# Two row normalisations in halves, two weight splits moved to VectorE, and a shifted row schedule in a hybrid decoder block

**Profile.** How to read it: one execution, slowest core, us unless ns; L and a number is a source line. 1 busy time by engine, 2 the same in 40 slices (tenths; PEclk the granted TensorE clock), 3 DMA queues, 4 the chain that set the end, 5 groups by cost and what they waited for, 6 DMA issues and landing times.

```text
span 3893.4 us, 60822 instructions
## 1 busy us (share of the span) xinstructions
PE 3761.8 (97%) x24471; PEld 3476.3 (89%) x24471; DVE 2715.6 (70%) x3363; ACT 1381.5 (35%) x1966; POOL 1130.6 (29%) x595
## 2 busy tenths in 40 slices
PE   8999999999999999999999999999998989999997
PEld 8999999999988888888888899999998867778885
DVE  4544555455788765566555587888877978988889
ACT  5544444444323100000000344566663333434442
POOL 0000000001634444445442562211113434334442
PEclk9999999999999999999999999999999999999998
DMA  5345555554689999999999459999999999999996
GB/s 187 109 160 181 181 181 183 183 183 175 246 338 385 408 422 397 408 394 404 395 395 358 179 200 387 370 355 367 368 370 382 417 398 385 387 402 398 407 411 250
DMA packets 209849, 1236.87 MB, mean 318 GB/s; under 512 B 20176, under 2 KB 53536, under 8 KB 66336
## 3 DMA queue, kind: packets, MB, share of 16 engines
q1 hardware_dynamic: 124448, 659.65, 44.6%
q0 software_dynamic: 73728, 536.90, 33.7%
q10 hardware_dynamic: 11520, 38.28, 2.4%
HBM read 1196.48 MB, written 37.75 MB: 317 GB/s over the span
## 4 chain that ended last, share of the span: by engine, by line
PE 83%; DMA 10%; DVE 5%; issue 1%; ACT 1%; SPq 0%; ACTq 0%; DVEq 0%
PE dense_ps L908 23%; PE dense_ps L897 13%; PE dense_ps L899 13%; PE dense_ps L898 13%; PE dense_ps L1148 6%; DMA wbuf<-in_peer_v_dram 5%; PE dense_ps L940 3%; PE score_ps L1148 3%; DMA wbuf<-in_w_units_dram 2%; DMA row<-in_peer_v_dram,expert 2%; DVE h L1186 2%; PE oT_ps L1148 1%; PE o_ps L1148 1%; PE o_ps L1033 1%; PE score_ps L1105 1%; DVE w_lo L1232 1%
## 5 line engine op out<-in xcount | busy, mean ns | idle before, releaser
L1232 DVE TENSOR_TENSOR w_lo<-wbuf,w_hi_r 128x1024 fp32r<-128x1024 f32 x800 | 972.1, 1222 | 567.6 <-ACT w_hi_r L554 567.2
L554 ACT ACTIVATE w_hi_r<-wbuf 128x1024 fp32r<-128x1024 f32 x872 | 917.2, 1059 | 1147.3 <-PE dense_ps L899 606.2
L897 PE MATMUL dense_ps<-act_hi,w_hi_r 128*128 128x256 f32 x4128 | 1181.5, 286 | 29.9 <-DVE w_lo L1232 29.2
L898 PE MATMUL dense_ps<-act_lo,w_hi_r 128*128 128x256 f32 x4128 | 1171.2, 284 | 0.0
L899 PE MATMUL dense_ps<-act_hi,w_lo 128*128 128x256 f32 x4128 | 1171.0, 284 | 0.0
L897 PEld LDWEIGHTS dense_ps<-act_hi,w_hi_r 128*128 128x128 f32 x4128 | 795.5, 193 | 40.5 <-DVE w_lo L1232 30.9
L505 POOL DMA_INDIRECT row<-in_peer_v_dram,expert x256 | 505.9, 1976 | 1066.8 <-DVE h L1186 1019.5
L898 PEld LDWEIGHTS dense_ps<-act_lo,w_hi_r 128*128 128x128 f32 x4128 | 795.5, 193 | 0.0
L899 PEld LDWEIGHTS dense_ps<-act_hi,w_lo 128*128 128x128 f32 x4128 | 795.1, 193 | 0.0
L908 PE MATMUL dense_ps<-xT,wbuf 128*128 128x256 f32 x3136 | 689.4, 381 | 0.8 <-ACT xT L539 0.8
L908 PEld LDWEIGHTS dense_ps<-xT,wbuf 128*128 128x128 f32 x3136 | 595.3, 191 | 86.5 <-issue 5.3
(11 more groups left out here) (220 smaller groups left out, 4217.5 us busy)
## 6 DMA issues: line engine op xcount, KB each, us to landing
wbuf<-in_w_units_dram SPq DMA_DIRECT2D x456, 1024.0 KB
wbuf<-in_peer_v_dram SPq DMA_DIRECT2D x128, 1024.0 KB
act_spill<-stage ACTq DMA_DIRECT2D x64, 256.0 KB, 8.0
gate_spill<-gbuf ACTq DMA_DIRECT2D x8, 2048.0 KB, 11.6
e_act<-act_spill SPq DMA_DIRECT2D x32, 512.0 KB
e_gate<-gate_spill SPq DMA_DIRECT2D x32, 512.0 KB
cT<-in_x_dram SPq DMA_DIRECT2D x2, 2048.0 KB, 10.6
row<-in_peer_u_dram,expert POOLq DMA_INDIRECT x256
```

The costliest lines, as they stand in the source:

```text
L554: act.activation(w_hi[:, j, :], wbuf[n % 2][:, j, :], ACT.Copy).then_inc(w_hi_ready, 1)
L897: nc.tensor.matmul(out, w[0], x[0], start=opens, stop=False)
L898: nc.tensor.matmul(out, w[0], x[1], start=False, stop=False)
L1232: V.tensor_tensor(w_lo[n % 2][:, j, :], wbuf[n % 2][:, j, :], w_hi[:, j, :].bitcast(F32), ALU.subtract).then_inc(lo_by_dve, 1)
```

**Timings so far.**

- median of 3 runs: 3897.1 us (3895.18 to 3897.7)
- the profiled execution: 3895.18 us, span 3893.4 us
- busy share of the span: TensorE 97%, VectorE 70%, ScalarE 35%, GpSimd 29%
- chain that ended last: TensorE 83%, DMA 10%, VectorE 5%
- one split to the low part: VectorE 1222 ns (line 1232), GpSimd 2433 ns (line 496)
- one gathered row on VectorE: 2286 ns dot (line 1181), 2346 ns update (line 1186)
- bytes moved: 1236.87 MB, mean 318 GB/s

**Task.**

```python
z = h @ w_in
attn = sliding_window_sink_attention(q, k, v, sinks) @ w_attn_out
conv = (cb * causal_short_conv(cc * ch, conv_w)) @ w_conv_out
mixed = (gates[..., :D] * attn + gates[..., D:] * conv) @ w_o
h = layer_norm(ALPHA * h + mixed, ln1_g, ln1_b)
# peer_ffn
q = (h @ w_q).reshape(T, 8, 2, 128)
s = einsum('thpc,hpnc->thpn', q, sub_keys)
top_s, top_i = top_k(s, 16)            # then the best 16 of the 16x16 sums, for each head
expert, gate = ..., softmax(best_s)
act = gelu(einsum('cd,chkd->chk', h, u_tab[expert]))
y = einsum('chk,chkd->cd', gate * act, v_tab[expert])
h = layer_norm(ALPHA * h + y, ln2_g, ln2_b)
```

**Change tried.**

- The layer norm between W_o and the query units runs in two pieces of 1024 columns, not four of 512, and TensorE waits for a piece at every fourth pair of transposes, not at every second.
- TensorE starts the query product after all four copies and splits of a group of transposes; before, it waited for each split as it came to it.
- The low parts of U units 2 and 3 are written by VectorE, not GpSimd; three of the splits of U unit 2 stand between the instructions of the last `find_keys`.
- ScalarE evicts U unit 1 ahead of the exponential of the gates.
- Rows of the gather: W_o units 66, 70 and 72 take 3 each in place of 1, 2 and 1, and the fourth U unit takes 1 in place of 2; the V units take what is left.

```diff
--- before.py
+++ after.py
@@ -80,7 +80,7 @@
 
 def by_pool(n, j):
 
-    return U_PQ < n < UNITS or UNITS + U_PQ < n < N_U + 4
+    return U_PQ < n < UNITS or UNITS + U_PQ < n < N_U + 2
 
 
 HI, POOL_LO, DVE_LO = {}, {}, {}
@@ -99,14 +99,14 @@
         left = ALL_ROWS - ROWS_TO[N_V - 1]
         return left * min(m + 1, 62) // 62 - left * min(m, 62) // 62
     if j >= 0:
-        return 0 if j < 2 else 1 if j < 3 else 2 if j < G_FIRST + 32 else 3
+        return 0 if j < 2 else 1 if j < 4 else 2 if j < G_FIRST + 32 else 3
     if r < U_Q:
         return 5
     if r < U_GA:
         return 6
     if r < U_PQ - 2:
-        return 1 if r == U_OUT else 2 if r == U_OUT + 4 else 4 if r % 4 == 0 else 3
-    return 1 if r == U_PQ - 2 else 0
+        return 4 if r % 4 == 0 else 3
+    return 3 if r == U_PQ - 2 else 0
 
 
 ROWS_TO = {UNITS - 1: 0}
@@ -514,11 +514,11 @@
             pool.wait_ge(dense_ready, UNITS)
             for g in range(3, ROWS_TO[UNITS + U_PQ - 2] + 3):
                 gather(g)
-            for n in range(UNITS + U_PQ + 1, N_U + 4):
+            for n in range(UNITS + U_PQ + 1, N_U + 2):
                 low(n)
                 for g in range(ROWS_TO[n - 3] + 3, ROWS_TO[n - 2] + 3):
                     gather(g)
-            for g in range(ROWS_TO[N_U + 1] + 3, LATE_ROWS):
+            for g in range(ROWS_TO[N_U - 1] + 3, LATE_ROWS):
                 gather(g)
             pool.wait_ge(dense_ready, N_V)
             for g in range(LATE_ROWS, ALL_ROWS):
@@ -807,10 +807,11 @@
                     split_hi(n + 2, 2)
                 if not b:
                     move_transposes(2, 2)
-            act_unit(0)
+            for j in range(2):
+                act_unit(j)
             gate_exp(1)
 
-            for j in range(1, IDX_AT):
+            for j in range(2, IDX_AT):
                 act_unit(j)
             for t in range(TILES):
                 act.wait_ge(idx_ready, t + 1)
@@ -870,8 +871,8 @@
                         pe.wait_ge(tr_done, 16 + r - 2)
                     elif call != 2 and r >= 5:
                         pe.wait_ge(tr_lo, 8 * (call - call // 3) + r - 4)
-                    if call % 2 and r % 2 == 0:
-                        pe.wait_ge(h_ready, TILES * (4 * (call // 2) + r // 2 + 1))
+                    if call % 2 and r % 4 == 0:
+                        pe.wait_ge(h_ready, TILES * (call + r // 4))
                     for k in range(2):
                         for t in range(TILES):
                             last = nc.tensor.transpose(tr_ps(call, r)[:, k, t * P:(t + 1) * P],
@@ -898,7 +899,7 @@
                 nc.tensor.matmul(out, w[0], x[1], start=False, stop=False)
                 return nc.tensor.matmul(out, w[1], x[0], start=False, stop=closes)
 
-            def half_T(n, src, c, per=0, i=0, k0=0, k1=KT, used=1, opens=True, closes=True, split_at=None):
+            def half_T(n, src, c, per=0, i=0, k0=0, k1=KT, used=1, opens=True, closes=True):
 
                 for k in range(k0, k1):
                     j = 2 * c + k // 8
@@ -909,8 +910,6 @@
                                                 start=opens and k == 0, stop=closes and k == KT - 1)
                     if k % 8 == 0 and not plain(n):
                         split(n, j, per, i)
-                    if split_at is not None and k % 2 == 0:
-                        pe.wait_ge(tr_lo, split_at + k // 2 + 1)
                     if not plain(n):
                         last = passes(dense_ps[n % 4][:, c, :],
                                       (w_part(w_hi, n, k, j), w_part(w_lo[n % 2], n, k, j)),
@@ -1084,11 +1083,15 @@
                 acts = (act_hi, act_lo)
                 pe.wait_ge(dense_out, n)
                 transposes(2 * b + 1, hs[b], 0, 4)
+                pe.wait_ge(tr_done, 16 * b + 12)
+                pe.wait_ge(tr_lo, 8 * b + 12)
                 begin(n, 0, 0)
-                half_T(n, acts, 0, k1=8, split_at=8 * b + 8)
+                half_T(n, acts, 0, k1=8)
                 half_T(n, acts, 1, k1=8, used=0, opens=False)
                 transposes(2 * b + 1, hs[b], 4)
-                half_T(n, acts, 0, k0=8, used=2, closes=False, split_at=8 * b + 8)
+                pe.wait_ge(tr_done, 16 * b + 16)
+                pe.wait_ge(tr_lo, 8 * b + 16)
+                half_T(n, acts, 0, k0=8, used=2, closes=False)
                 half_T(n, acts, 1, k0=8)
                 for c in range(1, 8):
                     begin(n + c, 0, 0)
@@ -1431,7 +1434,7 @@
                     if c < 7:
                         split_lo(n + 1, 3)
                     split_lo(n + 2, 0)
-                    rows(n, 0, 2 if c < 6 else 1)
+                    rows(n, 0, 2)
                     if c % 2:
                         dve.wait_ge(out_step, 8 * b + c + 1 + START)
                         for t in range(TILES):
@@ -1439,29 +1442,27 @@
                                        ).then_inc(stats_step, 1)
                     split_lo(n + 2, 1)
                     split_lo(n + 2, 2)
-                    if c < 6:
-                        rows(n, 1, 2)
+                    rows(n, 1, 2)
 
                 for t in range(TILES):
                     dve.wait_ge(stats_step, 10 * b + 8)
                     V.bn_aggr(mv[:, t, :], bst[:, t, :, :].rearrange("p c s -> p (c s)")).then_inc(stats_step, 1)
                 dve.wait_ge(sd_ready, b + 1)
                 V.reciprocal(rstd[:, :], sd[:, :]).then_inc(ln_step, 1)
-                dve.wait_ge(ln_step, 9 * b + 1)
+                dve.wait_ge(ln_step, 5 * b + 1)
                 dve.wait_ge(ln1_in, 32 * (b + 1))
 
-                for c in range(4):
-                    part_c = slice(c * (D // 4), (c + 1) * (D // 4))
+                for c in range(2):
+                    part_c = slice(c * (D // 2), (c + 1) * (D // 2))
                     for t in range(TILES):
                         V.scalar_tensor_tensor(out=hs[b][:, t, part_c], in0=hs[b][:, t, part_c], scalar=mv[:, t, 0:1],
                                                in1=ln1[:, 0, part_c], op0=ALU.subtract, op1=ALU.mult
                                                ).then_inc(ln_step, 1)
                     for t in range(TILES):
-                        dve.wait_ge(ln_step, 9 * b + 2 + 2 * c + t)
+                        dve.wait_ge(ln_step, 5 * b + 2 + 2 * c + t)
                         V.scalar_tensor_tensor(out=hs[b][:, t, part_c], in0=hs[b][:, t, part_c], scalar=rstd[:, t:t + 1],
                                                in1=ln1[:, 1, part_c], op0=ALU.mult, op1=ALU.add).then_inc(h_ready, 1)
-                    if c % 2:
-                        split_transposes(2 * b + 1, 4 * (c // 2), 4 * (c // 2) + 4)
+                    split_transposes(2 * b + 1, 4 * c, 4 * c + 4)
                 split_lo(n0 + U_PQ, 3)
 
                 def pick(c):
@@ -1555,14 +1556,20 @@
                         V.tensor_tensor(onehot, place_of[a].unsqueeze(2).to_broadcast([P, 128, TOPK]),
                                         iota[:, 0:TOPK].unsqueeze(1).to_broadcast([P, 128, TOPK]), ALU.is_equal
                                         ).then_inc(key_step, 1)
+                        if b and w and a:
+                            split_lo(N_U + 2, 0)
                         dve.wait_ge(key_step, f + 6 + 3 * a)
                         oh = onehot.rearrange("p (h s) k -> p h s k", s=TOPK)
                         num = topf[:, a, :].rearrange("p (h k) -> p h k", k=TOPK)
                         V.tensor_tensor(oh, oh, num.unsqueeze(2).to_broadcast([P, 8, TOPK, TOPK]), ALU.mult
                                         ).then_inc(key_step, 1)
+                        if b and w and a:
+                            split_lo(N_U + 2, 1)
                         dve.wait_ge(key_step, f + 7 + 3 * a)
                         V.tensor_reduce(key_of[:, a, :, 64 * w:64 * w + 64], onehot.rearrange("p (t s) k -> p t s k", t=TILES),
                                         AX.X, ALU.add).then_inc(key_step, 1)
+                        if b and w and a:
+                            split_lo(N_U + 2, 2)
                         dve.wait_ge(key_step, f + 8 + 3 * a)
                     if not b:
                         V.scalar_tensor_tensor(out=expert[:, :, 64 * w:64 * w + 64], in0=key_of[:, 0, :, 64 * w:64 * w + 64],
```

**Outcome.** Change in run time: +0.57%.

The changed kernel takes 3910.19 us (median of 8) against 3889.19 us for the kernel before on the same chips: ratio 1.0057, 95% interval 1.0044 to 1.0070, which is by the ratio 22 us (17 to 27) more. The profiled execution has a span of 3914.9 us against 3893.4.

What follows compares the result with a forecast made beforehand. The prediction took TensorE's waits at the hand-overs and U start as the cost, with tail transfers running without pause at 397 GB/s. Sum: 9.6 + 3 + 12 + 2 - 9 = +17.6 us, thus 3914 us; range 3903 to 3924.

Steps and rivals of the forecast that it cites:

- the U start: Start of the U units: unit 2's first low part comes late on VectorE, TensorE idles about 10.5 us; 12 us lost.
- The hand-overs: W_o to query units, once per half: first product 3 us later, second group of transposes 1.8 us more; 9.6 us together.
- The late W_o block: Second half: two extra row updates of 2.35 us delay the last W_o block, taken about 3 us late.
- Rows: Last stages gather four fewer rows, 4.2 MB at 397 GB/s: 10.6 us less, of which 9 counted.
- added rows in W_o: In W_o the added rows meet near-full transfers: 2 us lost.
- The other side that the prediction named: Transfer-bound late stages absorb the U-start stall, keep the whole 10.6 us: 3899 us or less; faster 5%, same 10%.

**Why the prediction was nearly right in size, and which terms were off.**

Forecast was 17.6 us slower, 3914 us; measured 22 us (17 to 27) slower. The direction and the main cause held; one large term was 40% or more too small, and others were too large. In absolute time 3910.2 us lies below the 3914 forecast though the change cost more than forecast, because the kernel before, 3897.1 us in the three runs that the forecast started from, has a median of 3889.2 in eight.

- **Main cause: the start of the U units.** With the moved splits and the new ScalarE order put alone into the kernel before, it became 23 us slower (17 to 28), as much as with the whole change (22 us). TensorE waited there not at all before and waits 9.2 and 5.4 us after, each time coming back at a granted clock of 0.50 (1.2 GHz) over 4 us stretches; U unit 2 came out 20.0 us later.
- **The term that was mis-sized: 12 us for the U start, measured 20 us in the trace and 23 us in time.** The prediction saw the first stall: low parts of unit 2 wait on VectorE behind the compare of the key lookup (forecast 10.5 us of idling, measured 9.23; the compare came 1.3 us earlier after U unit 0, as a subtraction ahead of it took 0.42 us and not 1.76, see the last section). With the moved splits alone the kernel became 12 us slower (7 to 17), with that one stall, so for this edit the 12 us were right. The prediction did not follow the other edit, ScalarE evicting U unit 1 ahead of the exponential. That closes a loop through three engines: VectorE waits for the exponential ahead of the fourth split of unit 2; the exponential stands on ScalarE behind three splits of unit 3; these need TensorE to advance through unit 2, which then stops for the fourth split. VectorE stood idle for 7.8 us and TensorE for 5.4. The order alone, with the splits on GpSimd, cost nothing (ratio 1.0002, 0.9990 to 1.0014), so the second stall is the product of two edits. With ScalarE's order put back in the changed kernel the second stall went and U unit 2 came 7.8 us earlier after U unit 0, but the kernel was still 20 us slower (13 to 27): that this stall exists and why is shown, its price in time only roughly (11 us from one pair of kernels, 2 from the other, each uncertain by 8 to 9, an estimate from the intervals).
- **VectorE idled with the fourth split's input written.** Its high part was made at 2309.81 to 2310.87 us, and the split ran only after 2333.50, behind the wait of an unrelated sum. The Trainium skill, "TensorE: Matmul & The Clock Gate", the table at its head, has VectorE's queue as strict FIFO; the trace agrees with these two times.
- **The hand-overs: 9.6 us forecast for two, about 6 measured.** The layer norm in two pieces and the whole-group waits alone made the kernel 6 us slower (2 to 11), with 2.7 and 3.2 us in the trace where 4.8 each was forecast. The waits were about as forecast: at the second hand-over of the changed kernel the first product came 2.8 us later after the start of the norm (9.9 against 7.1; 3 forecast), and the second group of products waited 1.9 us where it had waited 0.2 (1.8 forecast). The prediction left out the clock. In the second half of the kernel before the first group of 48 products ran at a granted clock of 0.50 at its start (2169.5 to 2172.5 us) and took 7.3 us; in the changed kernel it ran at 1.00 (2182.5 to 2187.5) and took 5.8, which gives 1.5 us back. At the first hand-over of the changed kernel it began at 0.50 and took 7.1 against 7.8 before, and there the hand-over was 4.1 us longer than in the kernel before.
- **The late W_o block: 3 us forecast.** TensorE's wait for the normalised rows grew by 2.9 us with the new row schedule alone (9.4 against 6.5), though only 1.9 us of it was left at the next unit; there too fewer products of the first group, 4 and not 14, ran at the slow 0.41 us.
- **Rows: 9 us back in the late stages and 2 us lost in W_o were forecast.** With the row schedule alone the kernel became 5 us faster (1 to 9). With about 2 us lost at the hand-over, some 7 us come back, an estimate; 9 were forecast. The 2 us forecast for added rows in W_o do not show: the wait for weights there was 2.4 us with the rows alone and 3.2 before, and it varied from 3.2 to 5.3 among kernels with the rows as before. The V stretch itself varied between 736 and 759 us among profiles with the same rows and can't show these few us.
- **The other side that the prediction named,** that the late stages, bound by transfers, would take up the stall at the U start, did not come. With the U start alone changed 19.3 us were lost by U unit 2 in the trace, and the kernel was 23 us slower (17 to 28): nothing taken up that can be measured.

The parts add up: -5 for the rows, +6 for the hand-overs and +23 for the U start make +24 us against 22 measured, each part uncertain by 4 to 6 us. That the total came within 5 us of the forecast is in part luck: the U start was 8 to 11 us too small, the hand-overs 3.6 too large, and of the rows' terms the late block (1 us), the transfers in W_o (2) and the gain (2) were all too large, so that their sum, -4 forecast and -5 measured, came out. Open is how much of the hand-overs' 6 us is paid back later, what the second stall costs in time, and why the late stages vary by so much from run to run.

**What to carry to other kernels.**

Before a piece of work is moved to another engine, look up at what time its consumer needs it and where it will stand in the new engine's program order: a 1.2 us split behind a lookup cost 12 us (7 to 17). Edits to the order on two engines have to be followed together, along the whole loop of waits; here ScalarE's order cost nothing by itself, and beside the moved splits it made a second stall that put U unit 2 back by some 8 us. When late stages are bound by transfers, rows taken earlier can be a gain (some 7 us for four rows here, an estimate), but row updates ahead of a hand-over delay it: two of them, 4.8 us, made TensorE's wait 2.9 us longer.

**What the runs showed of the hardware.**

- One subtraction on VectorE with both inputs in SBUF (128x256) took 1756 ns in the kernel before, while GpSimd was busy with a split, and 424 ns in the changed kernel, where GpSimd had ended its last split at 2301.9 us. The rows, VectorE's and GpSimd's before and VectorE's after:

```profile
2292.10 1.76 DVE L1581 TENSOR_TENSOR gate<-mT 128x256 f32<-128x256 f32 x1
2286.43 7.15 POOL L496 TENSOR_TENSOR w_lo<-wbuf,w_hi_r 128x1024 fp32r<-128x1024 f32 x3 [1.55 <-ACT w_hi_r L554]
```

```profile
2305.14 0.42 DVE L1588 TENSOR_TENSOR gate<-mT 128x256 f32<-128x256 f32 x1
```

  The Trainium skill, "SBUF — State Buffer", section "SBUF: two separate sides", says that VectorE operations with two SBUF inputs and GpSimd operations that read SBUF take a shared pair of ports in turn, whole instructions at a time. That agrees with the 1.76 us: the subtraction ended at 2293.86, 0.3 us behind GpSimd's three splits. It agrees, too, with the compares and products of the key lookup, which have one of their two inputs in PSUM: they took 2.29 us beside GpSimd's splits and 2.28 to 2.29 us without them.
- After a stall of 5.4 us TensorE came back at a granted clock of 0.50, the same as after 9.2 us. At the two hand-overs of the changed kernel sixteen transposes and then an idle time of 1.5 us stand ahead of the first products; these began at 0.50 at the first (955.6 to 958.0 us), where TensorE had waited 8.7 us before the transposes, and at 1.00 at the second (2182.5 to 2187.5), where it had waited 11.5.
